# A two-layer block in split fp32r: the high and low activations pass the high weights in one 512-column matmul instead of two of 256

## What was changed

In the gb, outa, outb, wo, lora, rkv, qkv, ffn and down stages each block's two matmuls with the high weights become one: its moving operand is the high and the low activations, 2 x 256 columns, and it writes both halves of a bank. The matmul with the low weights still adds 256 columns to the first half. Where a bank is read, VectorE first adds the two halves into an SBUF tile with a `tensor_reduce` over the pair (`add_halves`); in wo and down it adds one half after the other to the residual. In gb, VectorE adds the halves into `tz` and ScalarE takes its sigmoid from there; before, ScalarE read the bank. The stages lora, outa and rkv change as outb does.

```diff
@@ -656,8 +656,9 @@
                 if b == 0:
                     act.wait_ge(y_used, SB + GO)
                     nc.scalar.activation(ug[:, :, :], ug[:, :, :], ACT.Gelu_apprx_tanh).then_inc(gelu_ready, 1)
-                finished(At(n0 + 2 * b + 1))
-                drain(ACT.Sigmoid, sgb[:, b, :], bank(At(g0 + b)), At(g0 + b))
+                g = At(g0 + b)
+                act.wait_ge(bank_free[g.c % 4], g.turns(4, 1))
+                nc.scalar.activation(sgb[:, b, :], tz[:, b % 2, :], ACT.Sigmoid).then_inc(gb_out, 1)
                 if b in (4, 5, 6, 7):
                     j = 4 * b - 16
                     nc.scalar.activation(sga[:, j:j + 4, :], sga[:, j:j + 4, :], ACT.Sigmoid).then_inc(ga_sig, 1)
...
@@ -979,6 +980,20 @@
             def bank(g):
                 return main[:, g.c % 4, 0:L]
+            def add_halves(dst, t):
+                return V.tensor_reduce(dst, t.rearrange("p (a n) -> p n a", a=2), AX.X, ALU.add)
+
+            def both(t):
+
+                link(add_halves(tmp[:, 1, :], t))
+                return tmp[:, 1, :]
+
+            def low_bank(g):
+                return main[:, g.c % 4, L:2 * L]
+
+            def total(g):
+                return both(main[:, g.c % 4, :])
+
             def evac(ins, g):
                 return ins.then_inc(bank_free[g.c % 4], 1)
...
@@ -988,7 +1003,8 @@
                 if k.i is not None or k.c >= 2:
                     dve.wait_ge(gate_out, k.v(-1))
                 dve.wait_ge(rstd_ready, 1)
-                evac(V.tensor_tensor(tz[:, k.c % 2, :], bank(g), rstd[:, :], ALU.mult), g)
+                evac(V.tensor_tensor(tz[:, k.c % 2, :], total(g), rstd[:, :], ALU.mult), g)
+                dve.wait_ge(bank_free[g.c % 4], g.turns(4, 1))
             def split_value(val, hi, lo, ready):
...
@@ -1192,8 +1208,15 @@
             conv(None, SB - 1, True)
             n0 = At(UNIT0["gb"])
+            g0 = BLOCK0["gb"]
             for b in range(16):
                 lead(n0 + 2 * b)
+                finished(n0 + 2 * b + 1)
+                if b >= 2:
+                    dve.wait_ge(gb_out, b - 1)
+                g = At(g0 + b)
+                t = main[:, g.c % 4, :]
+                evac(add_halves(tz[:, b % 2, :], t), g)
             n0, g0 = At(UNIT0["outa"]), BLOCK0["outa"]
             for b in range(16):
...
@@ -1227,7 +1251,7 @@
                 split_lo(At(n0 + b + 3))
                 dve.wait_ge(unit_used, n0 + b + 1)
                 g = At(g0 + b)
-                evac(V.tensor_tensor(tmp[:, 0, :], bank(g), sgb[:, b, :], ALU.mult), g)
+                evac(V.tensor_tensor(tmp[:, 0, :], total(g), sgb[:, b, :], ALU.mult), g)
                 dve.wait_ge(bank_free[g.c % 4], g.turns(4, 1))
                 V.tensor_tensor(f[:, b % 2, :], tmp[:, 0, :], sga[:, b, :], ALU.add).then_inc(f_ready, 1)
                 if b:
...
@@ -1241,13 +1265,14 @@
             dve.wait_ge(x_again, 64)
             n0, g0 = UNIT0["wo"], BLOCK0["wo"]
             with dve.Fori(0, 4) as i:
-                link.loop(i, 4)
+                link.loop(i, 8)
                 for b in range(4):
                     step(At(n0, 8, i), b)
                     g = At(g0 + b, 4, i)
                     j = i * 4 + b
                     xj = blk(x, j)
-                    evac(V.tensor_tensor(xj, xj, bank(g), ALU.add), g)
+                    link(V.tensor_tensor(xj, xj, bank(g), ALU.add))
+                    evac(V.tensor_tensor(xj, xj, low_bank(g), ALU.add), g)
                     dve.wait_ge(bank_free[g.c % 4], g.turns(4, 1))
                     gj = gg[:, bass.ds(j, 1)]
                     V.tensor_scalar(blk(nh, j), xj, gj, None, ALU.mult).then_inc(res_ready, 1)
...
@@ -1294,7 +1319,7 @@
             for b in range(24):
                 step(At(n0), b)
                 g = At(g0 + b)
-                evac(V.tensor_tensor(zs[:, 1:L + 1], bank(g), rstd[:, :], ALU.mult), g)
+                evac(V.tensor_tensor(zs[:, 1:L + 1], total(g), rstd[:, :], ALU.mult), g)
                 dve.wait_ge(bank_free[g.c % 4], g.turns(4, 1))
                 link(V.tensor_tensor(tmp[:, 0, :], zs[:, 0:L], zs[:, 1:L + 1], ALU.subtract))
                 V.scalar_tensor_tensor(zr[:, b, :], tmp[:, 0, :], par_c("mix_rkv", b), zs[:, 1:L + 1],
...
@@ -1387,7 +1412,8 @@
                 if c == 0 and s >= 2:
                     dve.wait_ge(vt_mm, s - 1 + GO)
                     dve.wait_ge(sc_mm, s - 1)
-                V.tensor_tensor(qkv[:, 3 * (s % 2) + c, :], main[:, b % 2, 0:L], rstd[:, :], ALU.mult).then_inc(qk_free[b % 2], 1)
+                V.tensor_tensor(qkv[:, 3 * (s % 2) + c, :], both(main[:, b % 2, :]), rstd[:, :], ALU.mult).then_inc(qk_free[b % 2], 1)
+                dve.wait_ge(qk_free[b % 2], b // 2 + 1)
                 if b in (0, 1):
                     dve.wait_ge(head_mm, 2)
                     for c2 in range(2 * b, 2 * b + 2):
...
@@ -1633,7 +1659,7 @@
             ffn(None)
             with dve.Fori(1, FB // 2) as i:
-                link.loop(i, 4, 1)
+                link.loop(i, 8, 1)
                 ffn(i)
             link.done(FB // 2 - 1)
...
@@ -1649,7 +1675,8 @@
                     g = At(g0 + 4 * c + b, 4, i)
                     j = c * 4 + b if i is None else i * 4 + b
                     xj = blk(x, j)
-                    V.tensor_tensor(xj, xj, bank(g), ALU.add).then_inc(res_ready, 1)
+                    link(V.tensor_tensor(xj, xj, bank(g), ALU.add))
+                    V.tensor_tensor(xj, xj, low_bank(g), ALU.add).then_inc(res_ready, 1)
                     dve.wait_ge(res_ready, j + (KB + 1))
                     dve.wait_ge(sq_ready, j + (2 * KB + 1))
...
@@ -1692,6 +1721,21 @@
                     ins = nc.tensor.matmul(out, wlo[:, s, w], high[:, k, :], start=False, stop=(last and kk == kbs - 1))
                 ins.then_inc(unit_used, 1)
+            def pair(n, out, xs_, kb0, kbs, first, last, split=None):
+
+                s = n.c % RING
+                halves = out.rearrange("p (a n) -> p a n", a=2)
+                pe.wait_ge(lo_ready, n.v(1))
+                for kk in range(kbs):
+                    w = slice(kk * P, (kk + 1) * P)
+                    k = kb0 + kk
+                    if split and k % (split[2:] or (1,))[0] == 0:
+                        pe.wait_ge(split[0], split[1] + k // (split[2:] or (1,))[0] + 1)
+                    nc.tensor.matmul(halves, whi[:, s, w], xs_[:, :, k, :], start=(first and kk == 0), stop=False)
+                    ins = nc.tensor.matmul(out[:, 0:L], wlo[:, s, w], xs_[:, 0, k, :], start=False,
+                                           stop=(last and kk == kbs - 1))
+                ins.then_inc(unit_used, 1)
+
             def bank(g):
                 return main[:, g.c % 4, 0:L]
...
@@ -1708,6 +1752,18 @@
                 free(g)
                 whole(n, bank(g), xs_, split)
+
+            def pair_bank(g):
+                return main[:, g.c % 4, :]
+
+            def pair_whole(n, out, xs_, split=None):
+                pair(n, out, xs_, 0, 8, True, False, split)
+                pair(n + 1, out, xs_, 8, 8, False, True, split)
+
+            def pair_column(n, g, xs_, split=None):
+
+                free(g)
+                pair_whole(n, pair_bank(g), xs_, split)
             n0, g0 = UNIT0["u"], BLOCK0["u"]
             free(At(g0))
...
@@ -1783,12 +1839,12 @@
                 for b in range(4):
                     if b == 2:
                         pe.wait_ge(ga_copied, KB + GO)
-                    column(At(n0 + 2 * b, 8, i), At(g0 + b, 4, i), xs)
+                    pair_column(At(n0 + 2 * b, 8, i), At(g0 + b, 4, i), xs)
             n0, g0 = UNIT0["outa"], BLOCK0["outa"]
             pe.wait_ge(ya_ready, KB + 2)
             with pe.Fori(0, 4) as i:
                 for b in range(4):
-                    column(At(n0 + 2 * b, 8, i), At(g0 + b, 4, i), yas)
+                    pair_column(At(n0 + 2 * b, 8, i), At(g0 + b, 4, i), yas)
             n0, g0 = UNIT0["glu"], BLOCK0["glu"]
             for b in range(8):
                 free(At(g0 + b))
...
@@ -1797,11 +1853,11 @@
             with pe.Fori(0, 4) as i:
                 for b in range(4):
                     free(At(g0 + b, 4, i))
-                    unit(At(n0 + b, 4, i), bank(At(g0 + b, 4, i)), yos, 0, 8, True, True, (yo_ready, 0) if b == 0 else None)
+                    pair(At(n0 + b, 4, i), pair_bank(At(g0 + b, 4, i)), yos, 0, 8, True, True, (yo_ready, 0) if b == 0 else None)
             n0, g0 = UNIT0["wo"], BLOCK0["wo"]
             with pe.Fori(0, 4) as i:
                 for b in range(4):
-                    column(At(n0 + 2 * b, 8, i), At(g0 + b, 4, i), ms, (m_ready, 0) if b == 0 else None)
+                    pair_column(At(n0 + 2 * b, 8, i), At(g0 + b, 4, i), ms, (m_ready, 0) if b == 0 else None)
             def norm_total(n, w):
...
@@ -2134,12 +2190,12 @@
                 unit(At(n0 + b), bank(At(g0 + b)), (rwh, rwl), 0, 8, True, True)
             n0, g0 = UNIT0["ffn"], BLOCK0["ffn"]
```

(27 more changed lines are left out.)

## The program it belongs to

```python
proj = jnp.einsum('bld,dn->bln', h, w_in)                 # first layer; gb is its last 2048 columns
ya = jnp.einsum('blc,cd->bld', ya * jax.nn.silu(za), w_out_a)                     # "outa"
yb = jnp.einsum('blc,cd->bld', yb * jax.nn.silu(zb), w_out_b)                     # "outb"
m = jax.nn.sigmoid(ga) * ya + jax.nn.sigmoid(gb) * yb
x = x + jnp.einsum('bld,de->ble', m, w_o)                                         # "wo"
...
proj = (u @ w_in[l]).astype(jnp.float32)                                          # "lora", "rkv", "qkv"
...
gate, up = jnp.split(u @ w_gate_up[l], 2, axis=-1)                                # "ffn"
h = h + (jax.nn.silu(gate) * up) @ w_down[l]                                      # "down"
```

## Where the time went without the edit

| what | value |
|---|---|
| time, median of 3 runs | 2239.95 us (2217.25 to 2246.97) |
| the profiled execution's own time | 2239.29 us |
| its span | 2237.6 us |
| TensorE (PE) busy | 2187.9 us, 98% |
| TensorE weight loads (PEld) busy | 2133.6 us, 95% |
| VectorE (DVE) busy | 1567.2 us, 70% |
| ScalarE (ACT) busy | 1041.0 us, 47% |
| GpSimd (POOL) busy | 269.7 us, 12% |
| granted TensorE clock, mean | 0.994 of full speed |

### Profiler output for the unedited kernel

One profiled execution on the slowest core, in us unless ns is written; L12 is line 12 of the kernel. 1 busy time (PEld: TensorE's weight loads), 2 busy tenths in 40 slices (PEclk: granted clock), 3 DMA queues, 4 the chain that ended last, 5 costly groups with the idle time before them and its releaser, 6 DMA issues.

```text
span 2237.6 us, 51607 instructions
## 1 busy us (share of the span) xinstructions
PE 2187.9 (98%) x20556; PEld 2133.6 (95%) x20556; DVE 1567.2 (70%) x2060; ACT 1041.0 (47%) x1357; POOL 269.7 (12%) x178
## 2 busy tenths in 40 slices
PE   7999999999999999999999999899999999999997
PEld 7999999999999989999999888799999999999997
DVE  7899999999545677779766777676666666654444
ACT  6544444444544444566344445553343334444442
POOL 0355544444000000100011000000000000000000
PEclk9999999999999999999999999999999999999999
DMA  7555555555655655555555011255555555555553
GB/s 261 184 172 181 181 182 182 182 181 182 207 196 190 223 171 196 194 169 172 207 179 173 31 49 50 96 188 188 187 187 182 186 185 184 184 179 190 190 180 132
DMA packets 107104, 387.81 MB, mean 173 GB/s; under 512 B 12032, under 2 KB 12160, under 8 KB 106752
## 3 DMA queue, kind: packets, MB, share of 16 engines
q1 hardware_dynamic: 104400, 375.44, 50.7%
q0 software_dynamic: 2176, 9.78, 1.3%
q10 hardware_dynamic: 432, 1.21, 0.1%
HBM read 384.29 MB, written 2.10 MB: 173 GB/s over the span
## 4 chain that ended last, share of the span: by engine, by line
PE 79%; DVE 14%; issue 4%; ACT 2%; DMA 0%; DVEq 0%; SPq 0%; ACTq 0%
PE ps_main L1690 24%; PE ps_main L1691 23%; PE ps_main L1692 23%; DVE w_lo L976 6%; PE ps_aux L1918 2%; ACT w_hi L495 1%; PE ps_main L1918 1%; DVE m L1135 1%; DVE m L1136 1%; PE ps_main L1991 1%; DVE acc L1142 1%; PE ps_aux L1939 1%; DMA w_raw<-wmain 0%; DVE g_scan L1145 0%; PE ps_main L1992 0%
## 5 line engine op out<-in xcount | busy, mean ns | idle before, releaser
L976 DVE TENSOR_TENSOR w_lo<-w_raw,w_hi 128x1024 fp32r<-128x1024 f32 x718 | 917.9, 1295 | 445.5 <-ACT w_hi L495 440.1
L495 ACT ACTIVATE w_hi<-w_raw 128x1024 fp32r<-128x1024 f32 x718 | 747.4, 1047 | 725.3 <-PE ps_main L1692 696.7
L1690 PE MATMUL ps_main<-xs,w_hi 128*128 128x256 f32 x1664 | 463.7, 279 | 6.2 <-DVE w_lo L976 5.3
L1692 PE MATMUL ps_main<-xs,w_lo 128*128 128x256 f32 x1664 | 461.0, 277 | 0.0
L1691 PE MATMUL ps_main<-xs,w_hi 128*128 128x256 f32 x1664 | 460.9, 277 | 0.0
L1690 PE MATMUL ps_main<-x3s,w_hi 128*128 128x256 f32 x1408 | 395.8, 281 | 0.0
L1692 PE MATMUL ps_main<-x3s,w_lo 128*128 128x256 f32 x1408 | 395.7, 281 | 0.0
L1691 PE MATMUL ps_main<-x3s,w_hi 128*128 128x256 f32 x1408 | 395.7, 281 | 0.0
L1690 PEld LDWEIGHTS ps_main<-xs,w_hi 128*128 128x128 f32 x1664 | 313.4, 188 | 14.1 <-DVE w_lo L976 9.8
L1692 PEld LDWEIGHTS ps_main<-xs,w_lo 128*128 128x128 f32 x1664 | 313.5, 188 | 0.0
L1691 PEld LDWEIGHTS ps_main<-xs,w_hi 128*128 128x128 f32 x1664 | 313.2, 188 | 0.0
(11 more groups left out here) (420 smaller groups left out, 3774.9 us busy)
## 6 DMA issues: line engine op xcount, KB each, us to landing
w_raw<-wmain SPq DMA_DIRECT2D x622, 512.0 KB, 3.4
w_raw<-wdown SPq DMA_DIRECT2D x80, 512.0 KB, 3.7
w_raw<-wdown SPq DMA_DIRECT2D x16, 256.0 KB, 2.7
bias<-bias POOLq DMA_DIRECT2D x8, 384.0 KB, 3.6
x_res<-xt POOLq DMA_DIRECT2D x4, 512.0 KB, 6.9
out<-x_res SPq DMA_DIRECT2D x3, 512.0 KB, 2.8
x_first<-xt SPq DMA_DIRECT2D x2, 512.0 KB, 7.2
x_first<-xt ACTq DMA_DIRECT2D x2, 512.0 KB, 9.8
```

Source lines behind the costliest of these rows:

```text
L495: nc.scalar.activation(whi[:, s, 0:width], raw[:, s, 0:width], ACT.Copy).then_inc(hi_ready, 1)
L976: V.tensor_tensor(wlo[:, s, 0:width], raw[:, s, 0:width], whi[:, s, 0:width].bitcast(F32), ALU.subtract)\
L1690: nc.tensor.matmul(out, whi[:, s, w], high[:, k, :], start=(first and kk == 0), stop=False)
L1692: ins = nc.tensor.matmul(out, wlo[:, s, w], high[:, k, :], start=False, stop=(last and kk == kbs - 1))
```

## On the chip

The kernel now needs 1.4% more time.

The changed kernel took 2270.09 us (median of 10 runs, 2267.97 to 2273.82) against 2242.32 us for the kernel before (10 runs, 2217.25 to 2251.97). The ratio is 1.0145, with a 95% interval of 1.0111 to 1.018: 1.5% slower, where the prediction said 2190 us. The profiled execution took 2272.11 us with a span of 2270.4 us, for 2237.6 us before.

A forecast was written before the change was run, and what follows sets the result against it. The prediction took TensorE to bound nearly all changed stages: 68 us gained there less 15 us of VectorE cost makes 53 us, about 2187 us, stated as 2190, range 2150 to 2235 us.

The forecast's parts named there:

- forecast gain of 68 us: Changed stages, TensorE: 2112 row blocks gain 24 ns each (feed-forward and down), 1712 others gain 10 ns each, 68 us.
- a weight load that hides barely behind them: TensorE, gate and feed-forward stages: 6 to 11 ns of each 256-column matmul, over 106.7 ns, are weight load, not columns.
- priced the long matmul, with one load, at 215 ns: Changed stages: 512-column matmul 215 ns, 256-column one still 113, so a row block takes 329 ns, for 339 or 353 before.
- plain f32 matmuls of 512 columns: TensorE: these start 0.43 us apart, two cycles per column plus 2 ns, so behind long matmuls almost nothing is left over.
- The gain of 24 ns for each row block in the feed-forward and down stages: Feed-forward and down: 2112 row blocks at the slow pace, 353 ns each before, fall to 329 ns.
- strongest counter-case: Excess belongs to each column or the stage's pace: nothing gained, VectorE's cost left, about 2255 us; no separate chance given.
- VectorE's price: VectorE's added reads, some 0.75 us more per output block with its wait, cost 15 us in all.
- 8 in outb: Outb: VectorE needs about 3.2 us per output block against TensorE's 2.7, some 8 us over 16 blocks.
- 7 in the attention projections: Attention projections: VectorE's 75 us of 100 become 89, giving lost stretches of some 7 us over 24 blocks.
- The forecast that the feed-forward stage would hide the added reads: Feed-forward stage: the added reads raise VectorE from 61% to some 78% busy, which costs nothing.

## Afterwards

### Why the prediction was wrong

**Main cause.** The forecast gain of 68 us was none, because a 512-column fp32r matmul holds TensorE twice as long as a 256-column one. In the changed kernel it takes 235.0 ns beside 118.3 ns. Run alone with one weight load for each, and with nothing else at work, it took 226.7 ns, twice the 113.3 ns of the best short ones. The time over 256 columns at 2.4 GHz (106.7 ns) belongs to the columns, 1/16 more at the least, and not to the weight load or the instruction. So merging two matmuls left the feed-forward and down stages, three quarters of a millisecond, where they were: 497.7 us became 497.9 and 262.2 became 262.7. With VectorE's new reads but three short matmuls again the kernel took 2266.47 us, with the long ones 2270.09. What was left is cost, and most of it is VectorE's: with the long matmuls but the reads of before the kernel took 2249.23 us, 20.9 us less than the changed kernel.

**The step that failed.** The prediction saw that 256 columns took 113.1 or 117.6 ns, put the 6 to 11 ns over 106.7 down to a weight load that hides barely behind them, and so priced the long matmul, with one load, at 215 ns. Its support was plain f32 matmuls of 512 columns, whose records start 0.43 us apart, two cycles for each column and 2 ns more. Each of these matmuls leaves two records (the twelve at the start of the program of matmuls alone left 24), so one takes 0.86 us and not 0.43. That showed at most that plain f32 pays nothing for each column beyond whole cycles; it was no price for fp32r, which takes its columns at another rate. The rows of before held a sign against it: an excess that is 6 ns in one stage and 11 ns in another, for the same load of the same size, is hardly a fixed price of that load. The gain of 24 ns for each row block in the feed-forward and down stages also let the short matmul fall from 117.6 to 113 ns beside the long one, for which no reason was given; it stayed at 118.3. The prediction named this as its strongest counter-case (the excess belongs to each column, time about 2255 us) and had the direction and the cause right there. It did not take it for the likeliest case.

**What the counter-case missed: two paces.** Three short matmuls go either at 340 or at 353 ns for a row block, and keep the pace that they took up at the last stop. Alone, at the kernel's own SBUF places, 24 of 48 stretches of three went at 340 and 24 at 353; all 48 stretches of one long and one short matmul settled at 353, and four of those that followed a 340 stream without a stop fell to 353 within one row block. In the kernel before, gb, outa, glu, outb and wo ran at 340 by how they had started, ffn and down at 353. That the latter was a matter of the start too shows in ffn itself, in the timeline of the kernel before: its first 16 row blocks went at 340, until a plain f32 matmul for the norm came between (two records), and from there to the end it was 353.

```profile
1482.85 0.28 PE L1690 MATMUL ps_main<-x3s,w_hi 128*128 128x256 f32 x1
1482.96 0.28 PE L1691 MATMUL ps_main<-x3s,w_hi 128*128 128x256 f32 x1
1483.07 0.28 PE L1692 MATMUL ps_main<-x3s,w_lo 128*128 128x256 f32 x1
1483.19 0.59 PE L1809 MATMUL ps_aux<-acc,const 128*128 128x256 f32 x2
1483.43 0.47 PE L1690 MATMUL ps_main<-x3s,w_hi 128*128 128x256 f32 x1
1483.73 0.28 PE L1691 MATMUL ps_main<-x3s,w_hi 128*128 128x256 f32 x1
1483.85 0.28 PE L1692 MATMUL ps_main<-x3s,w_lo 128*128 128x256 f32 x1
1483.97 0.28 PE L1690 MATMUL ps_main<-x3s,w_hi 128*128 128x256 f32 x1
```

With the matmul change alone (readers as before, the product of the high weights and the low activations left out) the kernel took 2249.23 us and its span was 13.1 us longer than in the profile of before: gb, outa and wo lost 3.1 to 3.4 us each. Even glu, whose code is the same, lost 0.85 us, because it took over the pace of the stage ahead. With VectorE's part alone (three short matmuls again, into both halves of the bank) the kernel took 2266.47 us, and its short matmuls in gb went at 353 as well; so the slow pace of one stage in one run is no proof against a form of matmul, and it took the runs of matmuls alone to tell. Which pace led into gb was not the change's doing: the scan's matmuls at 566 us turned a stretch at 353 into one at 340 in the two kernels with the reads of before, and one at 340 into one at 353 in the three with VectorE's reads or a part of them, and the code up to there is the same in all five. So the 13.1 us hold against a profile of before that came to gb at 340; against one at 353 the 7.7 us of gb, outa and glu would not be lost. By the times of many runs the matmul change alone costs 0.5% (ratio 1.0049, 1.0009 to 1.0089).

**VectorE's price.** It was forecast as 15 us, 8 in outb and 7 in the attention projections. Against the kernel with the matmul change alone the full change cost 19.7 us of span: 9.4 in outb, 5.7 in lora and rkv (where TensorE waited 3.9 us for VectorE's part of the weights and 0.3 without the new reads), 3.1 in the attention projections, 2.2 in wo, and no more than 0.5 in any other stage; wout was 1.0 shorter. The sum is near, but partly by luck: lora, rkv and wo had been put at nothing, and the attention projections at twice what they cost. The way it comes about in outb was not foreseen either. VectorE is not full in outb; it and ScalarE wait for each other once in each output block, and the added read of 0.69 us lengthens that ring from 3.46 to 4.18 us, against 2.8 us of TensorE's work. The ring was there before the change: in the kernel before, the same rows of VectorE also start 3.45 us apart, against 2.7 us of TensorE's work, so in the second half of outb the forecast gain of TensorE could not have shown. With outb alone put back to three short matmuls and one read the kernel took 2258.24 us, and outb 48.1 us instead of 57.5. The forecast that the feed-forward stage would hide the added reads was right: VectorE went from 61% to 73% busy there and the stage stayed (78% had been forecast, though 35 more reads of 0.75 us in 200 us make 74%).

**The sum.** Forecast: 68 us less and 15 more. Measured, as differences between the spans of one profile of each kernel: 0 for the merging itself, 13.1 more with the matmul change alone, nearly all of it the slow pace, 19.7 more for VectorE's reads and the waits that they lengthen, together 32.8 us (2237.6 to 2270.4).

**Still open.** What fixes the pace at a stop was not found; waits of different length and plain matmuls ahead of a stretch led to either, though some stops, as the one ahead of gb, led from one pace to the other each time. The times of the kernel before range over 35 us, those of the kernel after over 6 us. A feed-forward stage and down at 340 instead of 353 ns would be 2112 x 13.3 ns = 28 us, about as much, but no profile here caught such a run, so that this is the cause of the range is not shown.

### What to carry to other kernels

Before merging matmuls to save an overhead, see whether that overhead grows with the columns: a stretch of nothing but the merged form, timed alone, says it in one run, and a figure from another data type does not. Where an evicting engine and another one wait for each other in every output block, a new read is paid at its full length there, however idle both look in the busy shares. When a stage that was not touched changes its pace, look at what runs ahead of it, and compare forms over many starts.

### What the runs showed of the hardware

- fp32r streamed at 17/16 of the 2.4 GHz column time at best: 113.3 ns for 256 columns and 226.7 ns for 512, the same with all else quiet and with 327 GB/s of DMA and a busy VectorE. The Trainium skill ("TensorE: Matmul & The Clock Gate", section "Back-to-back issue gap") gives N / 2.4 + 2.5 ns as the isolated gap of a single matmul at the full clock, some 216 ns for 512 columns, and less for a stream; the fp32r stretches here do not agree with it, and the measurement decides.
- The pace is a lasting property of a stream: 340.0 or 353.3 ns for 768 columns as three matmuls and 353.3 as a long and a short one at the kernel's places, 360.0 and 346.4 or 353.3 with the tiles at other places. The steps are about 6.7 ns, 16 cycles at 2.4 GHz. A stream holds its pace for hundreds of microseconds at a granted clock of 1.00 (gb to outb before, some 230 us; ffn and down, some 740).
- A `tensor_reduce` over the two halves of a bank took 689 ns, 512 values as dear as a plain read of 512; adding the second half straight to the residual in wo took 413 ns.
